# A transposed input, an S5 projection started from it, and two weight slices in native fp32

**Trace summary.** How to read it: one execution, slowest core, us unless ns; L and a number is a source line. 1 busy time by engine, 2 the same in 40 slices (tenths; PEclk the granted TensorE clock), 3 DMA queues, 4 the chain that set the end, 5 groups by cost and what they waited for, 6 DMA issues and landing times.

```text
span 905.9 us, 19082 instructions
## 1 busy us (share of the span) xinstructions
PE 897.6 (99%) x5286; PEld 787.2 (87%) x5286; DVE 724.2 (80%) x1643; ACT 559.1 (62%) x1128; POOL 426.3 (47%) x342
## 2 busy tenths in 40 slices
PE   8999999999999999999999999999999999999998
PEld 6777888999999999999999999888888888888886
DVE  7979545299997449999999986888888888888886
ACT  7859566655544566666666665666566566565563
POOL 5875288888888987777777773000000000000000
PEclk9999999999999999999999999999999999999999
DMA  9835050566766666556555556777767777767773
GB/s 334 287 112 187 1 209 24 202 208 230 232 230 222 219 222 211 195 184 221 190 194 195 210 196 221 257 242 240 245 233 243 244 243 239 247 232 242 245 243 127
DMA packets 67755, 191.52 MB, mean 211 GB/s; under 512 B 6672, under 2 KB 8592, under 8 KB 67728
## 3 DMA queue, kind: packets, MB, share of 16 engines
q1 hardware_dynamic: 67440, 191.09, 61.6%
q10 hardware_dynamic: 288, 0.10, 0.0%
HBM read 173.86 MB, written 17.30 MB: 211 GB/s over the span
## 4 chain that ended last, share of the span: by engine, by line
PE 94%; DVE 3%; ACT 1%; DMA 1%; issue 0%; POOL 0%; SPq 0%; DVEq 0%
PE ps L442 22%; PE ps L444 22%; PE ps L443 22%; PE ps L754 13%; PE ps L756 6%; PE ps L764 3%; PE ps L708 1%; DVE ps L827 1%; PE ps L753 1%; DVE routing L827 1%; DMA xs<-in_x 1%; PE ps L710 1%; DVE ps L1005 1%; PE ps L727 0%; PE ps L602 0%; PE ps L434 0%
## 5 line engine op out<-in xcount | busy, mean ns | idle before, releaser
L1643 ACT ACTIVATE w_hi<-raw 128x512 fp32r<-128x512 f32 x512 | 307.9, 628 | 129.9 <-PE ps L444 129.0
L1805 POOL TENSOR_TENSOR w_lo<-raw,w_hi 128x512 fp32r<-128x512 f32 x256 | 327.0, 1298 | 72.9 <-ACT w_hi L1643 72.6
L827 DVE TENSOR_TENSOR w_lo<-raw,w_hi 128x512 fp32r<-128x512 f32 x256 | 177.3, 693 | 54.4 <-ACT w_hi L1643 40.0
L442 PE MATMUL ps<-w_hi,hot_gate 128*128 128x512 f32 x512 | 199.2, 389 | 0.0
L443 PE MATMUL ps<-w_lo,hot_gate 128*128 128x512 f32 x512 | 199.2, 389 | 0.0
L444 PE MATMUL ps<-w_hi,hot_gate 128*128 128x512 f32 x512 | 199.2, 389 | 0.0
L754 PE MATMUL ps<-h_both,w_hi 128*128 128x512 f32 x504 | 181.4, 397 | 0.0
L442 PE MATMUL ps<-h_both,w_hi 128*128 128x256 f32 x520 | 147.3, 283 | 0.0
L444 PE MATMUL ps<-h_both,w_lo 128*128 128x256 f32 x520 | 147.1, 283 | 0.0
L443 PE MATMUL ps<-h_both,w_hi 128*128 128x256 f32 x520 | 147.1, 283 | 0.0
L756 PE MATMUL ps<-h_both,w_lo 128*128 128x256 f32 x441 | 123.8, 281 | 0.0
(11 more groups left out here) (242 smaller groups left out, 1222.6 us busy)
## 6 DMA issues: line engine op xcount, KB each, us to landing
raw<-in_u_t SPq DMA_DIRECT2D x128, 512.0 KB, 3.4
raw<-in_v SPq DMA_DIRECT2D x128, 512.0 KB, 3.3
act_spill<-acts SPq DMA_DIRECT2D x62, 256.0 KB, 2.1
acts<-act_spill SPq DMA_DIRECT2D x62, 256.0 KB, 3.4
routing<-in_w_in SPq DMA_DIRECT2D x4, 2048.0 KB, 12.6
routing<-in_w_out SPq DMA_DIRECT2D x2, 2048.0 KB, 8.5
routing<-in_w_q SPq DMA_DIRECT2D x2, 2048.0 KB, 7.7
routing<-in_w_in SPq DMA_DIRECT2D x2, 1024.0 KB, 10.6
```

Source lines behind the costliest of these rows:

```text
L442: pe.matmul(dst, s_hi, m_hi, start=first and i == 0, stop=False)
L827: return V.tensor_tensor(out_, a, b, op)
L1643: A.activation(w_hi[:, 2 * (s % 2) + h, :], raw[:, s, h * HALF:(h + 1) * HALF], ACT.Copy)\
L1805: G.tensor_tensor(w_lo[:, slot, :], raw[:, s, h * HALF:(h + 1) * HALF], w_hi[:, slot, :].bitcast(F32), ALU.subtract).then_inc(lo_ready, 1)
```

**Timings so far.**

| what | before |
|---|---|
| median of 3 runs | 907.14 us |
| the profiled execution, its own time | 907.75 us |
| its span | 905.9 us |
| TensorE (PE) busy | 897.6 us (99%) |
| VectorE (DVE) busy | 724.2 us (80%) |
| ScalarE (ACT) busy | 559.1 us (62%) |
| GpSimd (POOL) busy | 426.3 us (47%) |
| PE's waits from 0 to 130 us, the largest | 2.1 us for x, 1.1 us for the first memset, 0.5 us for the first scaled chunk, 0.4 us for DVE's S5 states |

**Reference program.**

```python
def rms_unit(x):
    xf = x.astype(jnp.float32)
    return xf * lax.rsqrt(jnp.mean(xf * xf, axis=-1, keepdims=True) + EPS)

def rms_norm(x, g):
    return (rms_unit(x) * g.astype(jnp.float32)).astype(x.dtype)
...
        h = rms_norm(x, norm1_g[l])
        proj = h @ w_in[l]
        ua, qb, kb, vb, qc, kc, vc, gc = jnp.split(proj, SPLIT_POINTS, axis=-1)
        ya = s5_mixer(ua, s5_lam_re[l], s5_lam_im[l], s5_log_dt[l], s5_b_re[l], s5_b_im[l],
                      s5_c_re[l], s5_c_im[l], s5_d[l], s5_w_glu[l])
        ya = rms_unit(ya)
        yb = rms_unit(moba_mixer(qb, kb, vb, moba_q_g[l], moba_k_g[l], rope_cos, rope_sin))
        yb = yb.reshape(bsz, s, MOBA_W)
        yc = retention_mixer(qc, kc, vc, gc, ret_cos, ret_sin).astype(jnp.float32)
        y = jnp.concatenate([ya, yb, yc], axis=-1) * mix_out_g[l].astype(jnp.float32)
        x = x + (y.astype(x.dtype) @ w_out[l])
        h2 = rms_norm(x, norm2_g[l])
        x = x + peer_layer(h2, peer_w_q[l], peer_sub_keys[l], peer_u[l], peer_v[l])
```

**Patch.** The host also hands over x transposed and the first 256 weight columns in the layout of the buffer. The transposed x goes into SBUF in two halves on SyncE's queue, and the first weights in two halves on ScalarE's queue. TensorE's 16 transposes of x are gone, and 12 instead of 8 products on zeros come first. ScalarE scales chunks 0 to 3 and GpSimd chunks 4 to 7. ScalarE squares the transposed x in four pieces, VectorE adds them (partly in PSUM), and two products with a column of ones sum over the partitions. The first two slices of the first group are multiplied in native fp32 (one product per token tile, without halves). The order on TensorE is now: native slices 0 and 1, slices 2 and 3, transposes of u, slices 4 and 5, transposes of the S5 matrices, slice 6, first drive; the second drive comes after six slices of the second group instead of four. VectorE makes the low halves of chunks 0 and 1 later (they are first needed in the second group), and GpSimd those of the others and the high halves of 4 and 5. Scalar functions are in a new order with two small activations ahead of Exp and Sqrt. The rows of x are loaded later for the residual.

```diff
@@ -57,6 +57,7 @@
 FRONT = 5 * KC
 POOL_HIGH = (34, 36)
 TH0, TL0 = 6, 6
+NATIVE = 2
 TAIL = FRONT + 4 * KC
 MIX_ORDER = (6, 7, 0, 1, 2, 3, 4, 5)
 MIX_BANKS = (3, 7, 4, 5)
...
@@ -340,11 +346,8 @@
         @block.sync
         def _(sp):
             sp.dma_start(vec[:], vecs).then_inc(params_in, 16)
-            for t in range(TT):
-                sp.dma_start(xs[:, t, :], x[t * P:(t + 1) * P, :]).then_inc(x_in[t], 16)
-            first = w_src[0].rearrange("(k p) n -> p k n", p=P)
-            sp.dma_start(w_ring[0][:, 0:4, 0:S5_CH], first[:, 0:4]).then_inc(first_in, 16)
-            sp.dma_start(w_ring[0][:, 4:KC, 0:S5_CH], first[:, 4:KC]).then_inc(w_in_sem[0], 16)
+            for i in range(2):
+                sp.dma_start(xT[:, 4 * i:4 * i + 4], x_t[:, 4 * i:4 * i + 4]).then_inc(x_t_in[i], 16)
             sp.dma_start(times, consts[:, C_IOTA:C_N]).then_inc(times_in, 16)
             second = w_src[1].rearrange("(k p) n -> p k n", p=P)
             sp.dma_start(w_ring[1][:, 0:4], second[:, 0:4]).then_inc(second_in, 16)
...
@@ -359,9 +362,12 @@
                     sp.dma_start(decay_s, decay).then_inc(consts_in, 16)
                     sp.wait_ge(u_psum, TT)
                 elif 3 < n <= 8:
-                    sp.wait_ge(lo_ready, KC * (n - W_SLOTS))
+                    if n == 6:
+                        for t in range(TT):
+                            sp.dma_start(xs[:, t, :], x[t * P:(t + 1) * P, :]).then_inc(x_in[t], 16)
+                    sp.wait_ge(lo_ready, KC * (n - W_SLOTS) - NATIVE)
                 elif n > 8:
-                    sp.wait_ge(lo_ready, FRONT + KC * (n - W_SLOTS - 5))
+                    sp.wait_ge(lo_ready, FRONT + KC * (n - W_SLOTS - 5) - NATIVE)
                 sp.dma_start(w_ring[n % W_SLOTS], w_src[n].rearrange("(k p) n -> p k n", p=P))\
                     .then_inc(w_in_sem[n % W_SLOTS], 16)
...
@@ -446,31 +441,42 @@
             pe.wait_ge(zeros_ready, 1)
-            keep_warm(mv[:, 0, 0:P], 7, 8)
-            pe.wait_ge(con_in, 16)
-            transpose_rows(xs, x_in)
+            keep_warm(mv[:, 0, 0:P], 7, 12)
             for k in range(KC):
                 if k == 0:
                     pe.wait_ge(first_in, 16)
                 if k == 4:
                     pe.wait_ge(w_in_sem[0], 16)
-                pe.wait_ge(full_act if k < 4 else full_dve, k % 4 + 1)
+                pe.wait_ge(full_act if k < 4 else full_pool, k % 4 + 1)
                 for t in range(TT):
                     mm = pe.matmul(ps[:, 4 + 3 * t, 0:S5_CH], hT[:, k, t * P:(t + 1) * P], w_ring[0][:, k, 0:S5_CH],
                                    start=(k == 0), stop=(k == KC - 1))
                     if k == KC - 1:
                         mm.then_inc(u_psum, 1)
+            pe.wait_ge(zeros_ready, 6)
+            pe.wait_ge(ss_ready, 1)
+            for t in range(TT):
+                mm = pe.matmul(ps[:, 5, t:t + 1], x_ss[:, t * P:(t + 1) * P], ones, start=True, stop=True)
+            mm.then_inc(ss_psum, 1)
+
+            def native_slices(ks):
+
+                pe.wait_ge(second_in, 16)
+                for k in ks:
+                    for t in range(TT):
+                        mm = pe.matmul(ps[:, t, :], hT[:, k, t * P:(t + 1) * P], w_ring[1][:, k, :], start=(k == 0), stop=False)
+                    mm.then_inc(half_used, 1)
+
             def by_slices(n, ks):
                 for k in ks:
                     m = KC * (n - 1) + k
                     if n == 1:
-                        pe.wait_ge(th_ready, min(k + 1, TH0))
-                        if k in (4, 5):
-                            pe.wait_ge(tl_first, k - 3)
-                        else:
-                            pe.wait_ge(tl_ready, k + 1 if k < 4 else k - 1)
+                        pe.wait_ge(th_pool if k in (4, 5) else th_ready, k - 3 if k in (4, 5) else k - 1)
+                        pe.wait_ge(tl_ready, k - 1)
+                    if k == 0 and n == 2:
+                        pe.wait_ge(tl_first, 2)
                     if k == 0 and n == 2:
                         pe.wait_ge(bb_ready, 1)
                     if k == 0 and n == 3:
...
@@ -512,28 +518,30 @@
                                        start=True, stop=True)
                 mm.then_inc(s_psum, 1)
-            by_slices(1, range(0, 1))
+            native_slices(range(NATIVE))
+            by_slices(1, range(2, 4))
+            pe.wait_ge(con_in, 16)
             pe.wait_ge(u_tok_ready, TT)
             for c in range(S5_C):
                 for t in range(TT):
                     mm = pe.transpose(ps[:, 5, c * S + t * P:c * S + (t + 1) * P], u_tok[:, t, c * P:(c + 1) * P], ident)
             mm.then_inc(uT_psum, 1)
-            by_slices(1, range(1, 2))
+            by_slices(1, range(4, 6))
             pe.wait_ge(bb_ready, 1)
             for r in range(2):
                 for c in range(S5_C):
                     mm = pe.transpose(ps[:, 6, (r * 2 + c) * P:(r * 2 + c + 1) * P],
                                       bb[:, r, 4 * c:4 * c + 4, :].rearrange("p j c -> p (j c)"), ident)
             mm.then_inc(bT_psum, 1)
-            by_slices(1, range(2, 3))
+            by_slices(1, range(6, 7))
             pe.wait_ge(u_ready, 1)
             pe.wait_ge(bT_ready, 1)
             drive(0)
-            by_slices(1, range(3, KC))
-            by_slices(2, range(0, 4))
+            by_slices(1, range(7, KC))
+            by_slices(2, range(0, 6))
             pe.wait_ge(turn_ready, S5_C)
             drive(1)
-            by_slices(2, range(4, KC))
+            by_slices(2, range(6, KC))
             turn_heads(0)
             by_slices(3, range(0, 6))
             pe.wait_ge(states_ready, 2)
...
@@ -886,12 +895,16 @@
                        cols(V_GQK + b, half_rope).unsqueeze(1).to_broadcast([P, TT, half_rope]), ALU.mult))
             settle()
-            dve.wait_ge(sumsq_x, TT)
-            for k in range(4, KC):
-                dve.wait_ge(t_psum, k // 2 + 1)
-                V.tensor_scalar(hT[:, k, :], ps[:, k // 2, (k % 2) * S:(k % 2 + 1) * S], cols(V_G1 + k, 1), None,
-                                ALU.mult).then_inc(full_dve, 1)
-            dve.wait_ge(full_dve, 4)
+            sq_p = ps[:, 2, :]
+            for i in (1, 2):
+                dve.wait_ge(sq_x, i + 1)
+                step(tt(sq_p, sq_p, x_sq[:, i], ALU.add))
+            dve.wait_ge(sq_x, 4)
+            did(tt(x_part, sq_p[:, 0:S], x_sq[:, 3, 0:S], ALU.add))
+            did(tt(sq_p[:, S:2 * S], sq_p[:, S:2 * S], x_sq[:, 3, S:2 * S], ALU.add))
+            settle()
+            tt(x_ss, sq_p[:, S:2 * S], x_part, ALU.add).then_inc(ss_ready, 1)
+            dve.wait_ge(ss_ready, 1)
             def phase_turns(c, bank, phi):
...
@@ -901,16 +914,13 @@
                 now = times.unsqueeze(1).unsqueeze(1).to_broadcast([P, 2, 2, S])
                 rate = phi[:, js].rearrange("p (b j) -> p b j", b=2).unsqueeze(3).to_broadcast([P, 2, 2, S])
                 step(tt(turns, now, rate, ALU.mult))
+                rstd_of(1, 0, TT, rx[:, 0:TT]).then_inc(rx_ready, 1)
                 step(V.tensor_scalar(pair(xr[:, js]), turns, ROUND, None, ALU.add))
                 V.scalar_tensor_tensor(pair(zb[:, js]), pair(xr[:, js]), -ROUND, turns, ALU.add, ALU.subtract)\
                     .then_inc(turn_ready, 1)
             dve.wait_ge(times_in, 16)
             phase_turns(0, 2, phi)
-            rstd_of(1, 0, TT, rx[:, 0:TT]).then_inc(rx_ready, 1)
-            for k in (4, 5):
-                dve.wait_ge(th_ready, k + 1)
-                tt(h_lo[:, k, :], hT[:, k, :], h_hi[:, k, :].bitcast(F32), ALU.subtract).then_inc(tl_first, 1)
             dve.wait_ge(mag_ready, 1)
             dve.wait_ge(trig_ready, 1)
             dve.wait_ge(turn_ready, 1)
...
@@ -942,6 +952,9 @@
             did(tt(bb[:, 0], bb[:, 0], t_a, ALU.subtract))
             settle()
             tt(bb[:, 1], bb[:, 1], t_b, ALU.add).then_inc(bb_ready, 1)
+            for k in range(2):
+                dve.wait_ge(th_ready, k + 3)
+                tt(h_lo[:, k, :], hT[:, k, :], h_hi[:, k, :].bitcast(F32), ALU.subtract).then_inc(tl_first, 1)
             dve.wait_ge(bT_psum, 1)
             dve.wait_ge(u_ready, 1)
             V.tensor_copy(bT, ps[:, 6, :].rearrange("p (a s) -> p a s", a=4)).then_inc(bT_ready, 1)
...
@@ -1412,19 +1426,18 @@
             def transposed_high(gain, n, order=range(KC), banks=range(4), first=0):
                 for i, k in enumerate(order, first):
-                    act.wait_ge(t_psum, 4 * n + i // 2 + 1)
+                    act.wait_ge(t_psum, 4 * (n - 1) + i // 2 + 1)
                     if n == 2:
                         act.wait_ge(half_used, FRONT + KC + k + 1)
                     place = H2_PLACE[k] if n == 2 else k
                     A.activation(h_hi[:, place, :], ps[:, banks[i // 2], (i % 2) * S:(i % 2 + 1) * S], ACT.Copy,
                                  scale=cols(gain + k, 1)).then_inc(th_ready, 1)
-            def squares_x(t):
-
```

(127 more changed lines are left out.)

8 lines of the change are left out of this document (4 added, 4 removed).

**After the run.** Change in run time: +0.56%.

The changed kernel took 912.52 us (median of 6 runs, 909.51 to 913.69), the kernel before 907.12 us (6 runs, 906.58 to 907.9). The ratio is 1.0056, 95% interval 1.0039 to 1.0072: slower by 0.56%, 5.4 us between the medians. The profiled execution took 912.14 us, span 910.3 us, 4.4 us more than the span before.

What follows compares the result with a forecast made beforehand. The prediction took TensorE to bound the kernel. It summed 1.0 us gained less 0.65 plus 0.6 less some tenths to about 0.9 us gained: 906.2 us, range 904.7 to 907.8 us.

Steps and rivals of the forecast that it cites:

- The landing of the first data: S5 projection start: first halves of transposed x and weights there at about 8.0 us, projection from 8.4 us, 1.25 us earlier.
- The length of the projection: S5 projection: GpSimd's last scaled chunk comes at 14.5 us, so it ends at about 15.4 us, 1.0 us earlier than before.
- The native slices: Slices 0 and 1 in native fp32: 3.4 us against 2.75 us in halves, taking 0.65 us back.
- The small waits that go away: Between slices 0 and 3 on TensorE: about 0.6 us of small waits and restarts go away.
- The drives: First S5 drive about 4 us later; VectorE catches up nearly all of it, the second drive may wait some tenths.
- The way to a slower kernel: GpSimd behind at slices 2-5, VectorE's late start reaching third drive and S5 states: 909.2 us; slower by over 0.2%: chance 0.09.

**Why the prediction was wrong.**

The kernel got slower by 5.4 us, outside the range. The main cause of the measured outcome is that the first weights came late on the second queue in pieces of 1 KB, and that the wait for them also halved TensorE's clock. With those weights in pieces of 4 KB, and nothing else altered, the changed kernel took 907.78 us instead of 912.52 us: 4.7 of the 5.4 us, and in the profiles the S5 projection ended at 14.01 us instead of 18.36 us. Beside it stands a smaller cause of its own, the new places of the S5 drives: in the kernel before they alone cost 1.5 us (908.68 against 907.21 us). The two add up to more than 5.4 us because the late weights also hid a gain: the end at 14.01 us is 2.4 us earlier than before. How much of the 4.7 us is the clock alone was not separated. The one execution of the changed kernel with the full clock took 909.51 us, 3.0 us less than the median, but it has no trace that shows when its weights landed.

- **The landing of the first data (failed).** The prediction let the first halves of the input and of the weights land together at about 8.0 us, "as many bytes as x was", and started the projection at 8.4 us. The input's first half was there by 5.9 us, the weights' at 9.6 us, and the projection started at 9.66 us, as before. Bytes were counted, and not which queue's bytes the engines take: the weights' rows of 256 columns lie 512 columns apart in the buffer and so are pieces of 1 KB, beside pieces of 4 KB on the other queue. With the weights on the input's queue, each half behind its half of the input, the first half was there by 7.7 us and the time was 908.96 us; in pieces of 4 KB on the second queue it landed at 6.5 us and the time was 907.78 us. The second half landed at 13.6 us in the changed kernel and at 9.2 us in pieces of 4 KB; the prediction had no term for it.
- **The length of the projection (failed).** It was to end at about 15.4 us, held back by GpSimd. GpSimd scaled four chunks in 2.33 us and held nothing back, but the 16 products took 8.70 us instead of 6.79 us, because after the 3.11 us gap the granted clock was half for much of it. The clock that was missing is 1.7 us; some 0.5 us of that would have gone on waiting for the second half of the weights anyway (an estimate from its landing at 13.6 us). The prediction had no term for the clock. With 19 instead of 12 products on zeros there was no gap at the start of the projection, the clock stayed full, and the kernel took 910.16 us, 2.4 us less; in that profile the first weights also landed 2.6 us sooner, so the two were not separated.
- **The native slices (mis-sized).** 0.65 us were put down for two slices; they took 3.54 us (18.86 to 22.40 us in the chain of waits) against the 2.75 us of halves, so 0.8 us. The sum over partitions, left out, took 0.36 us more (18.36 to 18.72 us).
- **The small waits that go away (failed).** 0.6 us were to be gained between the slices. Instead TensorE waited 0.43 us for GpSimd before slice 6 and 0.27 us behind the second drive. GpSimd had waited 3.03 us for ScalarE, which stood 4.05 us for the sum of squares behind the late projection, but that did not make the 0.43 us: with the weights in 4 KB pieces ScalarE stood only 1.0 us there, and TensorE's wait was the same 0.43 us. The trace shows another reason: ScalarE rounds slice 6 at 27.09 us, behind the copy of TensorE's transposes of u, for which it waited 0.90 us, and behind one activation of 1.05 us.
- **The drives (failed).** The first drive, and VectorE with it, was to come about 4 us later and VectorE to make it up, with some tenths of waiting at the second drive. The drive came 8.0 us later, VectorE began 8.3 us later, and TensorE waited 1.18 us. The four slices that now stand ahead of the first drive are 5.5 us by themselves (4 x 1.38). The slack behind the drive was looked for in VectorE's later work, but the second drive needs VectorE's turns, a rounding of 1.22 us that stands on VectorE behind all its work on the first drive and ends 12.0 us after that drive, and seven slices and the drive fill 10.7 us of them (7 x 1.38 + 1.06). That holds in the kernel before as well: with the drives alone moved to these places TensorE waited 0.90 us. The other 0.28 us come from VectorE's start on the drive, 1.56 us behind TensorE's, because three small operations ahead of it (128x32) took 2.85 us; where they took 1.69 us, with the weights on the input's queue, it started 1.28 us behind and the wait was 0.90 us. The first drive went back by four slices and the second by two. With the 4 KB pieces, putting the first drive one slice earlier took off 2.0 us more (905.8 us), and the wait was gone. By the code the drive waits for the rounding because it writes into the PSUM banks from which that reads, and the rounding takes nothing from the first drive, so putting it ahead on VectorE may do the same; that was not tried.
- **The way to a slower kernel (partly right).** The prediction named GpSimd's falling behind at slices 2 to 5, and VectorE's late start reaching the third drive and the S5 states, for 909.2 us. The wait for the states is 0.5 us after and was 0.4 us before, so nearly nothing was lost there, and at slices 2 to 5 TensorE did not wait for GpSimd; it was slice 6 and the second drive.

The prediction's own sum had a slip too: 1.0 less 0.65 plus 0.6 is 0.95 us before its "some tenths" of waiting are taken off, so 0.9 us left nearly nothing for them. Beside 5.4 us that is small.

The sum for the profiled executions, by their traces: projection 1.9 us, sum of squares 0.36 us, native slices 0.8 us, waits for VectorE and GpSimd 1.9 us, less about 0.6 us of small gaps and restarts that are gone, is 4.4 us, the difference of the spans. The last term is what is left over and was not measured by itself. Not shown is why the first weights landed 5.8 us after their issue in one execution and 8.4 us in another with the same transfers, and whether halves instead of native products would cost less here, since that was not tried. The best version that was run, with the 4 KB pieces and the earlier first drive, is at best 0.2% faster than the kernel before (ratio 0.9991, interval 0.9981 to 1.0).

**What to carry to other kernels.**

When transfers that are needed together go out on two queues, compare the lengths of their contiguous pieces as well as their bytes: here 1 KB against 4 KB on the second queue made the difference between 10.3 to 11.9 us and 7.5 to 7.9 us to the landing of the second half, and 4.7 us of the kernel's time. Price a new wait of TensorE's at its length and, where it may be followed by half the clock, at another 1.7 us: that much was missing behind three of the four such gaps below, and over 4 us behind one. When a step that another engine works on is moved, count the slices that are left between it and the next step that needs the answer, and look at every engine that takes its work in order behind that answer.

**What was not expected of the hardware.**

- Gaps of 3.11, 2.78, 1.92 and 1.18 us in TensorE's work were followed by a granted clock of 0.5. By the granted clock 1.7 us were missing each after those of 3.11, 1.92 and 1.18 us, and over 4 us after that of 2.78 us. Other gaps of 1.21 and 1.18 us were followed by no half clock, and nor was that of 1.89 us before the transposes in the kernel before. So the length of a gap did not decide it alone in these runs.
- The half clock can come late: after the gap that ended at 38.48 us the rows show 1.00 until 40.0 us and 0.50 from 40.0 to 43.0 us. It does not always wait for the end of the gap: in the run with the second drive put back it began within the gap of 2.78 us (0.68 in the stretch from 42.00 to 43.24 us).
- The first products of a run go at half pace, and the column of the granted clock does not show it. Twelve products on zeros took 5.49 us in the changed kernel (0.46 us each), and 19 took 6.43 us in another run. In the trace with 19 (two records for each product) a record starts every 0.213 us until 5.1 us and every 0.112 us after it. That is nearly the ratio of half and full clock (256 columns: 0.427 and 0.216 us a record in the projection), but the granted clock is 1.00 in the rows for both (bounds and length, then busy us and instructions of PE, the granted clock, the share of the DMA engines, GB/s):

```profile
3.00:5.00 2.00, 2.00 (x11) 1.00 0.92 257
5.30:7.30 2.00, 2.00 (x20) 1.00 1.09 396
```
